# Decoder-layer kernel: the index keys and head weights become one projection slab at the front of the prefix, the first 256 tokens get no index work, and a quarter of the modulation rows is summed on TensorE

## The diff under test

It touches the prefix, and the index work of blocks 0 and 1.

- `w_ada`: of each even load the second of its two row blocks (16 of 64 blocks) is no longer accumulated by VectorE. TensorE multiplies it with silu(c) in 8 products of one column and accumulates in PSUM, to which the sums of the VectorE part are added (`fourth_rows`, `column_sums`). The transposes of the first token group are put between these products, from load 22 on.
- Index keys (64 columns), head weights (16) and 48 columns of padding form one 128-column slab, loaded first. It is projected in each token group just ahead of the queries: normalized keys from rows 0 to 63, head weights by a small float32 transpose. The separate key projection (4 x 16 matmuls) and head-weight projection (16 x 16 matmuls) behind the queries are gone.
- Slabs 4 to 7 of the index queries now go token group by token group (groups 0, 3, 1, 2), and of group 0 only tokens 256 to 511 are projected. Index scores, threshold and mask transposes of blocks 0 and 1 are gone; their causal mask is written directly.
- 1/rms of `x` is exp(-0.5 ln(...)) on ScalarE instead of square root and reciprocal. Tiles move (a fifth `x` buffer in `M`, the keys behind the `x` buffers).

```diff
-    for tb in (p, 15 - p):
+    for tb in [tb for tb in (p, 15 - p) if tb >= 2]:
         for ch, (c0, cw) in enumerate(chunks(128 * (tb + 1))):
...
+        qi_order = [(p, tc) for tc in range(4) for p in range(4)] + [(p, tc) for tc in (0, 3, 1, 2) for p in range(4, 8)]
         def slab(n):
-            if n < 8:
-                return 4096 + 128 * n, 128, [(W[n % 4], 0, 128)], (("qi", n - 4, 3) if n >= 4 else None)
-            if n == 8:
-                return 5120, 80, [(W[0][:, :, 0:64], 0, 64), (W[0][:, :, 64:128], 0, 64), (wwi, 64, 80)], ("qi", 5, 3)
+            if n == 0:
+                return 5120, 80, [(kw[:, :, 0:80], 0, 80), (kw[:, :, 80:128], 0, 48)], None
+            if n < 9:
+                return 4096 + 128 * (n - 1), 128, [(W[(n - 1) % 4], 0, 128)], (("qi", n - 5, 3) if n >= 5 else None)
             p, i = divmod(n - 9, 4)
-            last = (p - 1, (3, 7, 13, 15)[i]) if p else (("ki", 3), ("wi", 15), ("qi", 6, 3), ("qi", 7, 3))[i]
+            last = (p - 1, (3, 7, 13, 15)[i]) if p else ("qi", 4 + i, 2)
...
 # loads (queue of SyncE)
+            load(0)
             for n in range(4):
                 load_x(4 + n)
-                load(n)
+                load(1 + n)
...
-            for n in range(4, 10):
+            for n in range(5, 10):
+                load(n)
+            for sl in range(4):
+                e.wait_ge(*d_qs[sl].at(20 + sl))
+            e.wait_ge(*t_x.at(3, 15))
+            load_qi(2)
+            load_qi(15)
+            for n in range(10, 14):
                 load(n)
...
 # ScalarE
-                e.activation(out=std[:, tb:tb + 1], in_=ss[:, tb:tb + 1], func=AF.Sqrt, bias=EPS, scale=1.0 / D).then_inc(*a_x.up("std", tb))
+                e.activation(out=std[:, tb:tb + 1], in_=ss[:, tb:tb + 1], func=AF.Ln, bias=epsc, scale=1.0 / D).then_inc(*a_x.up("ln", tb))
+                e.wait_ge(*a_x.at("ln", tb))
+                e.activation(out=rstd[:, tb:tb + 1], in_=std[:, tb:tb + 1], func=AF.Exp, scale=-0.5).then_inc(*a_x.up("std", tb))
...
                 for i in range(4):
                     if G < 3:
                         sum_sq(4 * G + 4 + i)
+                    if i == 0:
+                        e.wait_ge(*t_proj.at("ki", G))
+                        if G:
+                            e.wait_ge(*t_mod.at("kin", G - 1))
+                            e.wait_ge(*t_x.at("w", G - 1))
+                        e.activation(out=sqs[0], in_=PS[7], func=AF.Square).then_inc(*a_sq.up("ki", G))
+                        e.activation(out=kwf, in_=PS[7], func=AF.Identity).then_inc(*a_proj.up("kw", G))
                     take_qi(i, G)
...
 # VectorE
-                for i in range(2):
+                for i in range(2 if n % 2 else 1):
                     kh = 2 * r + i
...
-                if n in (20, 21, 22, 23):
-                    scale_x(n - 20)
-                if n >= 24:
-                    dh = 2 * (n - 24) + 1
+                if n in (14, 16, 18, 20):
+                    scale_x((n - 14) // 2)
+                if 22 <= n < 30:
+                    dh = 2 * (n - 22) + 1
...
 # TensorE
+            def fourth_rows(n):
+                q, r = divmod(n, 8)
+                e.wait_ge(*d_ada[n % 8].at(n))
+                for j in range(8 * q, 8 * q + 8):
+                    ins = e.matmul(out=PS[6 + j // 16][:, j % 16:j % 16 + 1], lhsT=adaw[n % 8][:, 1, (j % 8) * 128:(j % 8 + 1) * 128],
+                                   rhs=sc[:, 2 * r + 1:2 * r + 2], start=(j % 16 == 0 and r == 0), stop=False)
+                ins.then_inc(*t_ada.up(n))
...
             def index_query(p, tc):
                 n = nq[0]
                 nq[0] += 1
-                e.wait_ge(*p_cast.at(p, 1))
+                c0 = 0 if tc else 256
+                e.wait_ge(*p_cast.at(p + 1, 1))
                 if n >= 2:
                     e.wait_ge(*a_proj.at("qi", *qi_order[n - 2]))
                 for dh in range(16):
-                    ins = e.matmul(out=PS[4 + n % 2], lhsT=W[p % 4][:, dh, :], rhs=hT[:, dh, tc * 512:(tc + 1) * 512], start=(dh == 0), stop=(dh == 15))
+                    ins = e.matmul(out=PS[4 + n % 2][:, c0:512], lhsT=W[p % 4][:, dh, :], rhs=hT[:, dh, tc * 512 + c0:(tc + 1) * 512],
+                                   start=(dh == 0), stop=(dh == 15))
                 ins.then_inc(*t_proj.up("qi", p, tc))
...
+            for n in range(32):
+                if n % 2 == 0:
+                    fourth_rows(n)
+                if n == 22:
+                    e.wait_ge(*d_const.at("all"))
+                if 22 <= n < 30:
+                    transposes(0, range(2 * (n - 22), 2 * (n - 22) + 2))
+                if n % 8 == 7:
+                    column_sums(n // 8)
             for G in range(4):
-                transposes(G)
-                if G == 0:
-                    column_sums(3)
-                e.wait_ge(*a_x.at(G, 14))
-                e.wait_ge(*v_x.at(G, 15))
-                for p in range(4):
+                if G:
+                    transposes(G)
+                e.wait_ge(*p_cast.at(0, 1))
+                if G:
+                    e.wait_ge(*v_norm.at("ki", G - 1))
+                for dh in range(16):
+                    e.wait_ge(*(a_x, v_x)[dh % 2].at(G, dh))
+                    ins = e.matmul(out=PS[7], lhsT=kw[:, dh, :], rhs=hT[:, dh, G * 512:(G + 1) * 512], start=(dh == 0), stop=(dh == 15))
+                ins.then_inc(*t_proj.up("ki", G))
+                index_query(0, G)
+                e.wait_ge(*a_sq.at("ki", G))
+                e.matmul(out=PS[3], lhsT=topones, rhs=sqs[0], start=True, stop=True).then_inc(*t_mod.up("kin", G))
+                e.wait_ge(*a_proj.at("kw", G))
+                for t in range(0 if G else 2, 4):
+                    ins = e.transpose(out=PS[2][:, t * 128:(t + 1) * 128], in_=kwf[:, t * 128:(t + 1) * 128], identity=identf)
+                ins.then_inc(*t_x.up("w", G))
+                for p in range(1, 4):
                     index_query(p, G)
-            for p in range(4, 8):
-                for tc in range(4):
-                    index_query(p, tc)
-            e.wait_ge(*p_cast.at(8, 1))
-            for tc in range(4):
...
-                for dh in range(16):
-                    ins = e.matmul(out=PS[4 + tc % 2], lhsT=W[0][:, dh, :], rhs=hT[:, dh, tc * 512:(tc + 1) * 512], start=(dh == 0), stop=(dh == 15))
...
-            for tb in range(NB):
...
-                for dh in range(16):
-                    ins = e.matmul(out=PS[6 + tb % 2][:, 0:16], lhsT=hT[:, dh, tb * 128:(tb + 1) * 128], rhs=wwi[:, dh, :],
-                                   start=(dh == 0), stop=(dh == 15))
-                ins.then_inc(*t_proj.up("wi", tb))
+            for p, tc in qi_order[16:]:
+                index_query(p, tc)
             e.wait_ge(*v_norm.at("ki", 3))
+            e.wait_ge(*v_proj.at("wi", 3))
```

More of the change, by code:

```diff
@@ L168, in bisection @@
     yield 2.0, None
-    for tb in (p - 1, 16 - p):
+    for tb in [tb for tb in (p - 1, 16 - p) if tb >= 2]:
         for g in range((tb + 8) // 8):
@@ L343, in build_nc @@
         adas = RP_t[0][:, 0:8192].bitcast(F32)
-        xs = ([RI[:, 4096 * i:4096 * (i + 1)].bitcast(F32) for i in range(5)]
+        xs = ([RI[:, 4096 * i:4096 * (i + 1)].bitcast(F32) for i in range(4)] + [M[:, 0:4096].bitcast(F32)]
               + [mask_t[:, 4096 * i:4096 * (i + 1)].bitcast(F32) for i in range(2)] + [RP_t[1][:, 0:4096].bitcast(F32)])
-        xjunk = bmT_t[:, :]
-        identf = M[:, 3712:3968].bitcast(F32)
+        xjunk = RP_t[1][:, 6144:8192]
+        identf = M[:, 4096:4352].bitcast(F32)
         Pt = [P_t[:, i * 512:(i + 1) * 512] for i in range(4)]
@@ L353, in build_nc @@
         ones_bf = cbf[:, 128:256]
-        blockones = cbf[:, 256:384]
+        topones = cbf[:, 256:384]
         ctri = cbf[:, 384:512]
@@ L381, in build_nc @@
         t_mod = Sem("t_mod")
+        t_ada = Sem("t_ada")
         t_x = Sem("t_x")
@@ L491, in sp @@
                 e.wait_ge(*d_qs[sl].at(28 + sl))
[L492 to L496, removed]
             def load_gate(n):
@@ L588, in cast @@
                         e.tensor_copy(out=dst[:, 8 * hf:8 * hf + 8, :], in_=stg[hf][:, :, s0:s1]).then_inc(*p_cast.up(n, hf))
-            for n in range(4):
+            e.memset(kiT_hi[0:64, :], 0.0).then_inc(*p_const.up("ki_hi"))
+            e.wait_ge(*p_const.at("ki_hi"))
+            e.memset(kiT[64:128, :], 0.0).then_inc(*p_const.up("ki"))
+            e.wait_ge(*p_const.at("ki"))
+            for n in range(5):
                 cast(n)
             e.wait_ge(*t_mod.at("T", 3))
+            e.wait_ge(*a_x.at("ss", 15))
             for par in range(2):
@@ L605, in pool @@
                 e.memset(past[:, 2 * n:2 * n + 2, 0:n], 0.0).then_inc(*p_const.up("past"))
-            for n in range(4, 13):
+            for n in range(5, 13):
                 cast(n)
@@ L613, in pool @@
                     elif s[0] == "R":
-                        for tb in (p - 1, 16 - p):
```

(92 more changed lines are left out.)

84 lines of the change are left out of this document (37 added, 47 removed).

## The program it belongs to

```python
D_MODEL, BATCH, SEQ = 2048, 8, 2048          # x is (8, 2048, 2048) float32
IDX_HEADS, IDX_DIM, DSA_TOPK_MAX = 16, 64, 256
mod = jax.nn.silu(c) @ w_ada + b_ada         # w_ada is 2048 x 6144
shift, scale, gate = jnp.split(mod, 3, axis=-1)
h = _rms_norm(x, g_norm) * (1.0 + scale[:, None, :]) + shift[:, None, :]
proj = h @ w_in                              # w_in is 2048 x 9296
qa, ka, va, za, q_idx, k_idx, w_idx, qb, kb, vb, zb = jnp.split(proj, COL_SPLITS, axis=-1)
k_idx = _rms_norm(k_idx, k_norm_idx)         # 64 columns, shared by the 16 index heads
...
# for each query of attention "a": score every key, keep the best 256 that are causal
logits = jnp.einsum('bqhd,bsd->bqhs', qic, k_idx).astype(jnp.float32) * IDX_DIM ** -0.5
score = jnp.einsum('bqh,bqhs->bqs', wc.astype(jnp.float32), jax.nn.relu(logits)) * IDX_HEADS ** -0.5
score = jnp.where(causal[None], score, NEG_INF)
_, sel = lax.top_k(score, top_k)             # top_k = 256
valid = sel <= q_pos[None, :, None]
...
y = jnp.concatenate([ya, yb], axis=-1) @ w_out
return x + gate[:, None, :] * y
```

## The kernel as it stood

| | |
|---|---|
| time, median of 3 runs | 2259.95 us (2258.2 to 2263.84) |
| profiled execution, its own time | 2255.76 us |
| its span (slowest core) / all cores | 2254.2 us / 2244.1 to 2254.2 us |
| granted TensorE clock, mean of each core | 0.983 to 0.986 |
| TensorE matmul busy | 1971.2 us (87%) |
| VectorE / ScalarE / GpSimd busy | 1205.3 / 1233.5 / 212.8 us |
| DMA, HBM read / written | 185.55 / 25.17 MB |

### Its profile

One profiled execution on the slowest core, in us unless ns is written; L12 is line 12 of the kernel. 1 busy time (PEld: TensorE's weight loads), 2 busy tenths in 40 slices (PEclk: granted clock), 3 DMA queues, 4 the chain that ended last, 5 costly groups with the idle time before them and its releaser, 6 DMA issues.

```text
span 2254.2 us, 52878 instructions; the slowest of 8 cores (2244.1 to 2254.2 us)
## 1 busy us (share of the span) xinstructions
PE 1971.2 (87%) x17956; PEld 1260.3 (56%) x17956; DVE 1205.3 (53%) x2337; ACT 1233.5 (55%) x2700; POOL 212.8 (9%) x217
## 2 busy tenths in 40 slices
PE   0068979999898988999999988999999999889999
PEld 0045445656475655647475666576577677654444
DVE  5665021354646746575665648456557455555433
ACT  0137127587777767676767755668656655542000
POOL 0010211001001000000101010110101111330000
PEclk9979989999999999999999999999999999999999
DMA  9984422211102021111202021333333221575544
GB/s 288 332 255 145 122 71 71 48 43 28 48 25 71 25 46 48 46 37 37 52 25 66 26 49 39 102 109 91 108 111 89 76 58 40 157 205 158 159 151 144
DMA packets 255410, 214.13 MB, mean 95 GB/s; under 512 B 27441, under 2 KB 220337, under 8 KB 253105
## 3 DMA queue, kind: packets, MB, share of 16 engines
q1 hardware_dynamic: 241330, 189.77, 30.6%
q10 hardware_dynamic: 13824, 20.98, 2.5%
HBM read 185.55 MB, written 25.17 MB: 93 GB/s over the span
## 4 chain that ended last, share of the span: by engine, by line
PE 71%; ACT 10%; issue 7%; DVE 6%; DMA 3%; SPq 2%; ACTq 0%; DVEq 0%; POOL 0%; POOLq 0%
PE ps L1173 18%; PE ps L1177 16%; PE ps L1153 9%; PE ps L1234 5%; PE ps L1096 5%; PE ps L1193 5%; PE ps L1245 4%; PE ps L1224 4%; ACT P L728 4%; DMA hT<-w_ada 2%; ACT M L765 2%; PE ps L1201 2%; ACT sd L683 1%; DVE RP L835 1%; DVE P L989 1%
## 5 line engine op out<-in xcount | busy, mean ns | idle before, releaser
L728 ACT ACTIVATE P<-ps,small 128x128 bf16<-128x128 f32 (+2 forms) x1088 | 453.7, 479 | 265.4 <-PE ps L1193 154.8
L1173 PE MATMUL ps<-W,hT 128*128 128x128 bf16 x8192 | 497.7, 220 | 0.0
L1177 PE MATMUL ps<-hT,W 128*128 128x512 bf16 x2048 | 483.3, 382 | 2.5 <-DVE RP L944 2.3
L1173 PEld LDWEIGHTS ps<-W,hT 128*128 128x128 bf16 x8192 | 472.3, 98 | 13.9 <-issue 3.2
L765 ACT ACTIVATE M<-ps 128x512 bf16<-128x512 f32 (+3 forms) x640 | 319.6, 537 | 146.5 <-PE ps L1234 128.6
L588 POOL CAST W<-stg 128x1024 bf16<-128x1024 f32 (+1 forms) x150 | 167.9, 1145 | 1620.0 <-PE ps L1173 758.4
L1177 PEld LDWEIGHTS ps<-hT,W 128*128 128x128 bf16 x2048 | 195.6, 98 | 216.6 <-issue 11.0
L1021 DVE TENSOR_SCALAR_CACHE_REDUCE M<-RI,small 128x384 uint8<-128x384 f32 (+7 forms) x196 | 282.4, 1473 | 0.3
L1224 PE MATMUL ps<-RP,P 128*128 128x129 bf16 x2176 | 228.6, 220 | 48.8 <-DVE P L989 28.8
L989 DVE TENSOR_TENSOR P<-P,mask 128x512 bf16<-128x512 bf16 (+1 forms) x320 | 205.1, 660 | 120.2 <-ACT P L728 118.0
L1234 PE MATMUL ps<-RI 128*128 128x512 bf16 (+3 forms) x640 | 215.2, 348 | 26.8 <-ACT P L728 11.2
(11 more groups left out here) (126 smaller groups left out, 1927.7 us busy)
## 6 DMA issues: line engine op xcount, KB each, us to landing
stg<-w_in SPq DMA_DIRECT2D x144, 512.0 KB, 5.3
hT<-w_ada SPq DMA_DIRECT2D x32, 1024.0 KB, 23.9
M<-w_ada SPq DMA_DIRECT2D x64, 256.0 KB, 2.7
bmT<-x SPq DMA_DIRECT2D x42, 256.0 KB, 3.4
RI<-x SPq DMA_DIRECT2D x10, 1024.0 KB, 18.1
stg<-w_out SPq DMA_DIRECT2D x16, 512.0 KB, 6.5
M<-w_out SPq DMA_DIRECT2D x16, 512.0 KB, 7.7
M<-x SPq DMA_DIRECT2D x22, 256.0 KB, 3.5
```

What stands on the lines that cost most here:

```text
L728: ins = e.activation(out=Pt[k % 4][:, lo:hi], in_=PS[n % 3][:, lo:hi], func=AF.Exp, bias=biasc[:, bcol:bcol + 1], scale=1.0)
L1173: ins = e.matmul(out=bank[:, b * 128:(b + 1) * 128], lhsT=hT[:, dh, tb * 128:(tb + 1) * 128], rhs=W[r][:, dh, :], start=(dh == 0), stop=(d ...
L1177: ins = e.matmul(out=bank, lhsT=W[r][:, dh, :], rhs=hT[:, dh, i * 512:(i + 1) * 512], start=(dh == 0), stop=(dh == 15))
```

## On the chip

The kernel now needs 1.3% less time.

The changed kernel took 0.9869 of the time of the kernel before (95% interval 0.9837 to 0.9901), with undisturbed executions at 2229.97 and 2232.03 us. A second comparison gave 0.9874 (0.9859 to 0.9890), with four executions of 2231.7 to 2236.07 us beside six of the kernel before of 2258.88 to 2264.81 us. Times and ratios here are of executions in which no die of the chip ran at a lowered clock.

What follows compares the result with a forecast made beforehand. Loads and casts were to pace token group 0, TensorE the groups and, from 226.26 us, the query tail. Prefix -26, clock -2 and dropped index scores -4 summed to -32, or 2228 us, range 2207 to 2247.

Steps and rivals of the forecast that it cites:

- -26 us by the prefix: Prefix, up to phase 0's first projection: phase 0 starts at about 306 us instead of 331.70, 26 earlier.
- The main cause: Behind the last index queries: the 36.2 us of keys and head weights until 331.70 go, with TensorE the limit.
- The modulation vectors 12 to 20 us earlier: Prefix, VectorE: 16 steps of 1.30 us, 20.8 us, taken away, so vectors 12 to 20 us earlier; little of that lasts.
- Group 1 at 168 us: Prefix, token group 1: its transposes start at 168 us instead of 169.66, held by slab and x loads.
- 4.5 us more for each of groups 1 and 2: Prefix: each group adds a 3.5 us key slab and about 1 us of norm and transposes; group 3's queries start at 233.
- The tail of queries in 73 us: From group 3's queries to phase 0: 73 us instead of 105.4, with casts of slabs 4 to 7 perhaps costing 6.
- The strongest way to the other side: Prefix: loads and casts, not TensorE, pace groups and reordered slabs, adding some 30 us, for 2262 us; no separate chance given.
- 2 us by the clock: Phase 0's first step of 8 matmuls, 3.54 us, ran at a lowered clock before; worth 2 us.
- 4 us by the dropped index work: Index scores of blocks 0 and 1 dropped: an estimated 4 us saved.

## Afterwards

### Why the prediction's total was right and its account was not

The forecast was 2228 us, and the kernel takes 2230 to 2233; direction and size hold. Its sum was -26 us by the prefix, -2 by the clock and -4 by the dropped index work. Between two profiles, on all cores, it is -17.6 in the prefix, -8.6 in phases 0 and 1, and +2.5 in phases 8 to 16, or -23.6 in all. So the prefix fell 8.4 us short of its term and phases 0 and 1 gave 2.6 more than theirs, which does not make up for it. The rest lies in the executions: the profiled one of the kernel before took 2255.76 us, 5.7 less than the median of its kernel, and it is not known in which stretch it was quick. That the total came within 5 us of the median is in part luck.

**The main cause, forecast rightly.** In the kernel before, there were 36.2 us between the last index query (295.5 us) and phase 0 (331.7 us) with nothing to overlap them: four projections of keys with waits for their norm, 256 matmuls of 16 columns, and a wait for VectorE to build diagonals. In the changed kernel this serial tail is gone, and its keys and weights come out of one slab of 3.5 us in each token group. With 13.8 + 6.6 us of the same matmuls put back behind the queries as dead work, the kernel took 2253.1 us instead of 2232.9, and 2261.4 before. So of the 28.5 us between the medians, 20.2 come back with the TensorE work in that place alone. That it costs its full length was the step that mattered, and it was right. The other 15.8 of the 36.2 us were waits around this work, and no run put them back. Of the 36.2 us, 18.3 were lost again by the later and longer groups and the casts told below, so that phase 0 starts 17.9 us earlier.

**The modulation vectors 12 to 20 us earlier: wrong.** They came no earlier: the last column sums started at 142.8 us, against 142.5 (143.7 and 141.2 in the mean of the cores). The forecast took 16 steps of 1.3 us off VectorE and counted most of that as won. But 12 of the 16 lay before 100 us, where VectorE followed the loads: there its waits for `w_ada` grew from 46.1 to 58.6 us. Behind 100 us only 4 steps fell away, 22 before and 18 in the changed kernel (VectorE's steps alone: us, busy, clock, DMA share, GB/s):

```profile
100.00:147.00 47.00, 29.10 (x22) 0.80 0.82 255
100.00:147.00 47.00, 22.91 (x18) 0.89 0.81 244
```

The forecast also left out that these rows became work of TensorE in the same order as the transposes that VectorE waits for. Eight one-column products cost 3.5 us in the early part and 1.8 later, and VectorE waited 11.9 us for transposes, against 2.4 with this part of the change undone. With it undone the kernel took 2231.7 us in the median, against 2232.9 with it, so it is worth nothing. Rows of the changed kernel, 0 to 420 us, matmul and weight load (each product is recorded as two matmuls, so x256 are 128 products):

```profile
L1081 PE MATMUL ps<-small,hT 128*128 128x1 f32 x256 | 51.8, 332 | 51.0 <-DMA hT<-w_ada 51.0
L1081 PEld LDWEIGHTS ps<-small,hT 128*128 128x128 f32 x256 | 51.3, 306 | 51.5 <-issue 51.5
```

A product that streams one column pays for a full load of weights: the loads were busy 51.3 us, the matmuls 51.8. The Trainium skill, "TensorE: Matmul & The Clock Gate", section "Step-by-step: what each phase is for", says that the time of a weight load goes with the columns of the stationary tile; all loads of this row have 128, so no run here shows it.

**Group 1 at 168 us: wrong by 8.6 us.** It started at 176.6. That slabs and `x` loads pace group 0 was the right mechanism, but the forecast charged nothing for the fifth slab. It stands in one staging buffer that is loaded only when GpSimd has cast the one before, so a slab costs a round of load and cast. From the casts and TensorE's waits in group 0 of the changed kernel:

```profile
163.60 3.55 PE L1119 MATMUL ps<-hT,W 128*128 128x256 bf16 x16 [4.95 <-POOL W L597]
...
171.61 1.16 POOL L597 CAST W<-stg 128x1024 bf16<-128x1024 f32 x1 [3.27 <-DMA stg<-w_in]
173.03 3.57 PE L1119 MATMUL ps<-hT,W 128*128 128x256 bf16 x16 [5.88 <-POOL W L597]
```

TensorE spent 10.8 us waiting for casts there, and behind each wait the 16 half-width matmuls of a query took 3.55 us instead of the 1.91 of the two queries before. One slab less in this queue, by an early load, brought the last cast 3.8 us forward (1.0 in the mean of the cores) and the kernel nothing (2233.5 us in the median): the modulation vectors, which the early load itself delayed, and ScalarE's sums of squares were now the limit. So the queue paced group 0 as the change has it, and its chain shows two other limits within a few us; no run took the queue away without moving another limit.

**4.5 us more for each of groups 1 and 2: too much.** A group went from 23.9 to 26.9 us, 3 us more. The work was sized nearly rightly (3.45 us for the key slab and 0.7 for norm and transposes, where 3.5 and 1 were forecast), but a wait went: before, TensorE stood 1.3 us behind the transposes until the last copy was there, while the key slab takes the copies one by one as they come, so that from the first transpose to the first projection it is now 7.2 us instead of 8.5.

**The tail of queries in 73 us: nearly.** It took 76.3. The reordered slabs 4 to 7 waited 6.6 us for casts where 6 were forecast, and the first 19 matmuls behind the last of these waits took 4.85 us, at a granted clock of 0.50. The strongest way to the other side, some 30 us of added waits for loads and casts, came true in part: TensorE waited for casts 10.8 us in group 0 and 6.6 here. (30 us on top of 2228 are 2258; the 2262 given for it does not follow from the sum.)

**2 us by the clock: right in size for the first step, but phase 0 gained more from the new prefix.** The granted clock before, in stretches around the tail's end (us, TensorE, weight loads, VectorE, ScalarE and GpSimd busy, clock, DMA share, GB/s):

```profile
308.00:314.00 6.00, 4.17 (x19) 1.65 (x17) 1.57 (x3) 2.51 (x4) 0.62 (x1) 1.00 0.00 0
314.00:320.00 6.00, 3.20 (x97) 2.97 (x97) 2.28 (x7) 1.32 (x2) 1.41 (x2) 0.68 0.71 174
320.00:326.00 6.00, 4.46 (x146) 4.12 (x143) 1.57 (x9) 0.00 (x0) 0.00 (x0) 0.50 0.03 6
326.00:332.00 6.00, 1.97 (x32) 1.24 (x29) 4.28 (x4) 0.76 (x4) 4.08 (x2) 0.50 0.31 87
332.00:338.00 6.00, 5.85 (x25) 2.78 (x24) 2.10 (x1) 1.37 (x6) 3.38 (x2) 0.61 0.63 175
```

And in the changed kernel at the same place in the program:

```profile
314.00:320.00 6.00, 6.00 (x30) 2.68 (x28) 0.00 (x0) 3.91 (x8) 2.08 (x2) 1.00 0.78 205
```

Behind the waits of the key norm and the thin matmuls of 16 columns the clock was at 0.50 (1.2 instead of 2.4 GHz), and phase 0 began there. Its first 8 matmuls took 3.54 us, and 1.73 in the changed kernel. With the tail's matmuls put back they took 3.06, and phase 0 was 1.5 us longer (97.1 against 95.6). The Trainium skill, "TensorE: Matmul & The Clock Gate", section "Part 1: The HAM clock gate", has the same two levels, set by how busy TensorE has been. The levels agree. But where the thin matmuls were put back without waits between them, TensorE read as busy for 6.00 of 6 us in both stretches, and the clock fell from 1.00 to 0.50 all the same.

With the index part alone, which has the same index work and the old prefix, phase 0 took 101.6 us, 6.0 more than in the changed kernel. Its start shows where they are:

```profile
337.27 0.59 PE L1247 MATMUL ps<-M,RI 128*128 128x512 bf16 x1 [2.61 <-DVE RI L893]
...
338.50 2.92 PE L1179 MATMUL ps<-hT,W 128*128 128x512 bf16 x8
```

TensorE waited 2.6 us for the diagonals that VectorE builds from the head weights (none in the changed kernel, where they are built under the queries, from 249.8 us on), and the second step, behind this wait, took 2.92 us instead of 1.89. From the start of the first step to that of the fourth it took 13.6 us, against 8.0 in the changed kernel: 5.6 of the 6.0, of which 2.6 are the wait and the other 3.0 go with the lower clock.

**4 us by the dropped index work: a sum of two terms that the forecast did not see.** With this part alone, phase 1 is 6.8 us shorter and phase 0 4.5 us longer, 2.3 us in all. Phase 0 would be 4.4 us shorter, an estimate from these two numbers, but for a new wait of 8.9 us: block 14's index queries are loaded into the buffer that block 15 leaves at the very end of phase 0, and before, the scores of block 1 gave TensorE work while they came. In the changed kernel this wait is 8.4 us. With the scores of block 14 begun later the wait was gone and phase 0 was 9.1 us shorter, but phase 1 was 5.2 us longer, by waits for ScalarE, and the kernel took 2229.7 us.

**Left open.** Phases 8 to 16, which the change does not touch but for one wait on a mask, are 2.5 us longer in the profile of the changed kernel, 2.9 with the tail work back and 4.1 with the index part alone. The difference is at the end: from the first product of the output to the last of attention it took 71.5 us before and 74.3 in the changed kernel (means of the cores), at a granted clock of 0.97 and 0.95. All are held against the one profile of the kernel before, an execution quicker than its median by 5.7 us, so they may be that execution's and not the change's; no run shows it.

### What to carry to other kernels

Look for stretches where the engine that bounds the program does thin or waiting work with nothing to overlap it; folding that into a full-width tile of an earlier loop pays its whole length, less what the tile costs there, and also spares the next stage a start at the lower clock. Work taken off an engine where it waits for loads saves nothing: count only what lies behind the last such wait. Work moved from one engine to another joins the second engine's fixed order: ask what stands behind it there before counting the saving. Work that is dropped may have covered a load; look what the freed time would meet first.

### What the runs showed of the hardware that was not expected

A float32 product of one output column took as long as its weight loads: 51.8 us of matmuls and 51.3 of loads for 128 products. Eight such products (16 recorded matmuls) took 3.54 us in each of the sets that started between 80 and 125 us, and 1.84 us in those from 129 to 136 us, a factor of 1.9, while the clock row reads 1.00 in both:

```profile
100.00:115.00 15.00, 10.60 (x48) 10.17 (x48) 9.74 (x9) 1.19 (x2) 0.00 (x0) 1.00 0.99 310
...
130.00:136.00 6.00, 4.81 (x43) 4.51 (x42) 5.90 (x6) 1.20 (x2) 0.08 (x1) 1.00 0.51 103
```

The eight products of the last column sums, at 142.79 us, took 3.54 us again, and there the row reads 0.50. So by their durations the early sets ran at the lower level, and the row did not tell it; why, no run shows.

The 256 matmuls of 16 columns put back behind the queries took 6.59 us with no idle time of TensorE between them, and while they ran the granted clock fell from 1.00 to 0.50. No wait stands ahead of this fall.
